# Two encoder layers on eight cores: PSUM banks handed to the input tiles in another order, Toeplitz rows built between tiles 11 and 12, products of ones at the start of TensorE, and attention scores that alternate between the key heads

**Profile.** How to read it: one execution, slowest core, us unless ns; L and a number is a source line. 1 busy time by engine, 2 the same in 40 slices (tenths; PEclk the granted TensorE clock), 3 DMA queues, 4 the chain that set the end, 5 groups by cost and what they waited for, 6 DMA issues and landing times.

```text
span 514.7 us, 8680 instructions; the slowest of 8 cores (504.6 to 514.7 us)
## 1 busy us (share of the span) xinstructions
PE 445.0 (86%) x3446; PEld 359.6 (70%) x3446; DVE 298.3 (58%) x622; ACT 180.6 (35%) x375; POOL 116.1 (23%) x82
## 2 busy tenths in 40 slices
PE   3898893999398729977999999999989999999891
PEld 2676472888386616555759566777769999999891
DVE  3665974368995046959823674432376577554543
ACT  3434166531332023212327454322144343442520
POOL 2300010011010000000000023211007887877720
PEclk9999996999699858979899997999989999999996
DMA  8993796120639883494485706979671844662002
GB/s 241 327 311 123 213 318 217 62 103 2 248 101 220 211 240 100 155 316 155 168 303 214 292 24 209 338 220 313 236 272 47 319 167 167 189 188 74 2 0 83
DMA packets 37804, 96.33 MB, mean 187 GB/s; under 512 B 5220, under 2 KB 16516, under 8 KB 37636
## 3 DMA queue, kind: packets, MB, share of 16 engines
q1 hardware_dynamic: 30624, 89.26, 52.8%
q10 hardware_dynamic: 7140, 6.52, 4.3%
HBM read 90.22 MB, written 5.55 MB: 186 GB/s over the span
## 4 chain that ended last, share of the span: by engine, by line
PE 66%; DMA 12%; SPq 6%; DVE 5%; issue 4%; ACT 2%; POOL 2%; ACTq 1%; POOLq 0%; DVEq 0%
PE banks L769 16%; PE banks L601 11%; PE banks L602 10%; PE banks L603 10%; DMA raw<-in_ada 7%; SPq L498 5%; PE banks L708 4%; DMA raw<-in_nat 4%; PE banks L990 3%; PE banks L567 3%; PE banks L837 2%; ACTq L1185 1%; POOL pair L1453 1%; DMA raw<-in_dense 1%; PE banks L682 1%
## 5 line engine op out<-in xcount | busy, mean ns | idle before, releaser
L1453 POOL TENSOR_TENSOR pair<-raw,pair 128x1024 fp32r<-128x1024 f32 x25 | 61.8, 2492 | 191.6 <-ACT pair L1054 191.6
L601 PE MATMUL banks<-hh,pair 128*128 128x262 f32 (+1 forms) x320 | 92.3, 288 | 2.5 <-DVE hl L1833 1.4
L603 PE MATMUL banks<-hh,pair 128*128 128x262 f32 (+1 forms) x320 | 91.8, 287 | 0.0
L602 PE MATMUL banks<-hl,pair 128*128 128x262 f32 (+1 forms) x320 | 91.7, 287 | 0.0
L601 PEld LDWEIGHTS banks<-hh,pair 128*128 128x128 f32 x320 | 61.2, 191 | 4.5 <-issue 4.5
L769 PE MATMUL banks<-u_rows,raw 128*128 128x264 f32 (+1 forms) x208 | 61.3, 453 | 1.7 <-ACT u_rows L1080 1.1
L603 PEld LDWEIGHTS banks<-hh,pair 128*128 128x128 f32 x320 | 61.2, 191 | 0.0
L602 PEld LDWEIGHTS banks<-hl,pair 128*128 128x128 f32 x320 | 61.1, 191 | 0.0
L769 PEld LDWEIGHTS banks<-u_rows,raw 128*128 128x128 f32 x208 | 41.9, 206 | 22.2 <-issue 12.4
L601 PE MATMUL banks<-pair,hh 128*128 128x512 f32 x72 | 30.1, 419 | 8.7 <-ACT u_rows L1089 8.7
L1907 DVE SCALAR_TENSOR_TENSOR late<-banks,mod,late 128x6 f32<-128x6 f32 (+2 forms) x32 | 9.9, 350 | 36.9 <-PE banks L769 24.0
(11 more groups left out here) (319 smaller groups left out, 870.4 us busy)
## 6 DMA issues: line engine op xcount, KB each, us to landing
raw<-in_dense SPq DMA_DIRECT2D x48, 512.0 KB, 5.5
raw<-in_ada SPq DMA_DIRECT2D x42, 512.0 KB, 6.9
raw<-in_nat SPq DMA_DIRECT2D x16, 512.0 KB, 6.3
raw<-in_cols SPq DMA_DIRECT2D x9, 512.0 KB, 5.3
coef<-in_dense SPq DMA_DIRECT2D x6, 512.0 KB, 7.1
cos_t<-in_dense SPq DMA_DIRECT2D x6, 512.0 KB, 6.1
sin_t<-in_dense SPq DMA_DIRECT2D x6, 512.0 KB, 4.7
late<-in_fold SPq DMA_DIRECT2D x4, 512.0 KB, 14.1
```

What stands on the lines that cost most here:

```text
L601: pe.matmul(o, ah, bh, start=first_, stop=False)
L602: pe.matmul(o, ah, bl, start=False, stop=False)
L603: return pe.matmul(o, al, bh, start=False, stop=last_)
L1453: pool.tensor_tensor(low, slot(("dense", n)), hi.bitcast(F32), ALU.subtract)\
```

**Starting point.**

| | before |
|---|---|
| time, median of 3 runs | 519.1 us (515.14 to 520.12) |
| profiled execution | 516.49 us, span of its slowest core 514.7 us |
| spans of the other cores | 504.6 to 512.1 us |
| mean granted TensorE clock, die 0 and die 1 | 0.939 and 0.938 |
| TensorE busy | 445.0 us (86%) |
| VectorE, ScalarE, GpSimd busy | 298.3, 180.6, 116.1 us |
| TensorE busy between 170 and 190 us | 7.87 of 20 us, granted clock 0.76 |
| DMA moved | 96.33 MB, 187 GB/s on average |

**Computes.**

```python
def trunk(x, c, ...):
    for layer in range(2):
        mod = c @ w_ada[layer] + b_ada[layer]
        shift, scale, gate = split(mod)
        h = rms_norm(x, norm_g[layer]) * (1.0 + scale) + shift
        if layer == 0:
            q, k, v, g_a, u, g_s = split(h @ w_in_even)
            q, k = rope(q, pos), rope(k, pos)
            o_a = attention(q, k, v)       # 8 heads of 64, 2 key heads, 128 frames back, learned sinks
            o_s, hT = ssm_branch(u, h0, ...)   # complex diagonal states, then GELU and a GLU
            out = concat([o_a * silu(g_a), o_s * silu(g_s)]) @ w_out_even
        else:
            b_g, c_g, hv, g_c = split(h @ w_in_odd)
            yc = short_conv(c_g * hv, conv_w)
            out = (silu(g_c) * b_g * yc) @ w_out_odd
        x = x + gate * out
    return rms_norm(x, final_g)

def ssm_branch(u, h0, ...):                # f32, 32 groups of 16 channels, 64 states each
    abar = exp(dt * a);  bb = (abar - 1) / a * b
    h[t] = abar * h[t - 1] + bb @ u[t]     # over all 2048 frames
    y = real(c @ h) + d * u
    a, gl = split(gelu(y) @ w_glu + b_glu)
    return a * sigmoid(gl), h[-1]
```

**Patch.** The sample block leaves the ring of slots: it gets memory of its own in `late` and is loaded once the bias row is done, and its sums move ahead of chunk states 0. The banks of tiles 4, 5 and 6 are held for four uses. TensorE starts with six products of ones, and has one more after the first turn; the conditioning pairs 4 and 5 move into the loop, and pair 7 and the turn of part 1 each stand one tile later. VectorE's powers of C move ahead of tiles 9 to 11, TensorE's Toeplitz rows move from behind tile 12 to behind tile 11, chunk states 1 move behind tile 12, and ScalarE's and VectorE's parts follow. The scores of a query tile are computed for pairs 0 and 2 together, then 1 and 3, and within a step the products alternate between the two banks and so between key head 0 (rows 0 to 63) and key head 1 (rows 64 to 127).

```diff
@@ -87,9 +89,10 @@
     nat = 0
     for t in range(7, NTILE):
         n = 4 if t == 7 else 2 if t < 10 else 1
-        seq += [("nat", i) for i in range(nat, nat + n)] + [("samp", 0)] * (t == 11) + [("cols", t)]
+        seq += [("nat", i) for i in range(nat, nat + n)]  + [("cols", t)]
         nat += n
     seq += [("nat", i) for i in range(nat, NTILE)]
+    seq.insert(seq.index(("cols", 10)), ("samp", 0))
     ada = 16
     for name in DENSE:
         if name in ("q2", "gs0"):
@@ -113,7 +116,7 @@
     more = [HOME0 + 2, HOME0 + 3, HOME0 + 4]
     wide_ring = []
     for n, what in enumerate(LOADS):
-        if what[0] in ("fold", "bc"):
+        if what[0] in ("fold", "bc", "samp"):
             continue
         if what[0] == "cols" and what[1] in WIDE:
             s = NRAW + WIDE.index(what[1])
...
@@ -151,7 +154,7 @@
 VTILES = [(1, 2), (2, 3), (0, 1), (5, 4)]
 
 
-HOLD = {f"u{t}": 2 * KT + FIRST for t in range(FIRST)} | {"u8": 14, "u9": 5}
+HOLD = {f"u{t}": 2 * KT + FIRST for t in range(FIRST)} | {"u4": 4, "u5": 4, "u6": 4, "u8": 14, "u9": 5}
 
 
 def order():
...
@@ -176,14 +179,14 @@
     for k in range(KT):
         uses += [(f"ac{k}", ("ada_copied", k + 1)), (f"as{k}", ("gscale_set", k + 1))]
     uses += frames(4, 5, 6) + [("brow", ("bias_set", 1))] + frames(7) + [("bsum", ("bias_step", 4))] + powers(0, 1, 2, 3)
-    uses += frames(8) + powers(4, 5, 6, 7) + halves(0, 0) + frames(9) + halves(0, 1) + frames(10) + states(0)
-    uses += frames(11) + [("nc0", ("mean", 1))] + states(1) + frames(12) + [(f"tz{g}", ("kt_set", g + 1)) for g in range(2)]
+    uses += frames(8) + powers(4, 5, 6, 7) + halves(0, 0) + frames(9) + halves(0, 1) + frames(10) + [("nc0", ("mean", 1))] + states(0)
+    uses += frames(11) + [(f"tz{g}", ("kt_set", g + 1)) for g in range(2)] + frames(12) + states(1)
     uses += frames(13, 14, 15) + inputs(1) + [("v", ("v_copied", 1))]
     uses += [("su", ("su_out", 1)), ("vt", ("v_ready", 1)), ("vs", ("v_ready", 2))] + states(2)
     uses += [("k", ("cos_part", 1)), ("q0", ("cos_part", 2)), ("q1", ("cos_part", 3)), ("uts", ("us_turned", 1))]
     uses += states(3)
     uses += [("q2", ("cos_part", 4)), ("q3", ("cos_part", 5))] + [(f"ga{i}", ("gate", i + 1)) for i in range(4)]
-    scores = lambda t: [(f"s{t}_{j}", ("exped", 4 * t + j + 1)) for j in range(4)]
+    scores = lambda t: [(f"s{t}_{j}", ("exped", 4 * t + n + 1)) for n, j in enumerate(PAIRS)]
     uses += scores(0) + [(f"y{a}", ("gelu", 2 * a + 2)) for a in range(4)]
     for t in range(4):
         uses.append((f"gs{t}", ("gate", 5 + t)))
...
@@ -247,6 +250,7 @@
         late = sb("late", [P, 4608])
         fold_w = late[:, 0:4 * SLOT].rearrange("p (i n) -> p i n", i=4)
         xw = late[:, 0:KT * W].rearrange("p (k n) -> p k n", k=KT)
+        samp = late[:, 3 * SLOT:3 * SLOT + KT * (W - PCOLS)]
         H = late[:, 0:GROUPS * NY].rearrange("p (g n) -> p g n", g=GROUPS)
         q = late[:, GROUPS * NY:GROUPS * NY + 4 * N].rearrange("p (i n) -> p i n", i=4)
         x = late[:, GROUPS * NY + 4 * N:GROUPS * NY + 4 * N + KT * N].rearrange("p (k n) -> p k n", k=KT)
...
@@ -478,8 +482,6 @@
                     sp.wait_ge(E["x_split"], i + 1)
                 elif kind == "nat":
                     sp.wait_ge(E["nat_squared"], i + 1)
-                elif kind == "samp":
-                    sp.wait_ge(*filled("nc0"))
                 elif kind == "dense" and i < NWHOLE:
                     sp.wait_ge(*done_with(DENSE[i]))
                 elif kind == "dense":
@@ -520,6 +522,10 @@
                     sp.dma_start(ident[:, :], t_in["ident"]).then_inc(E["ident_loaded"], 16)
                     for dst, src in ((d_in[:, :], t_in["d"]), (tail[:, :, :, :], t_in["conv0"])):
                         sp.dma_start(dst, src).then_inc(E["const_loaded"], 16)
+                    continue
+                if kind == "samp":
+                    sp.wait_ge(*filled("brow"))
+                    sp.dma_start(samp, t_in["samp"]).then_inc(E["samp_loaded"], 16)
                     continue
                 before = AT[kind, i][2]
                 if before:
@@ -533,8 +539,7 @@
                 else:
                     sp.wait_ge(E["k_stored" if kind == "intra" else "c_stored"], 16 * (4 * L if kind == "intra" else 4))
                     src = scratch[0 if kind == "intra" else 1][:, SLOT * i:SLOT * (i + 1)]
-                to = slot((kind, i))
-                sp.dma_start(to[:, 0:KT * (W - PCOLS)] if kind == "samp" else to, src).then_inc(loaded((kind, i))[0], 16)
+                sp.dma_start(slot((kind, i)), src).then_inc(loaded((kind, i))[0], 16)
                 if (kind, i) == ("nat", 15):
                     store_toeplitz()
                 elif (kind, i) == ("dense", INDEX["c1"]):
...
@@ -576,6 +581,11 @@
                     mm = pe.matmul(ada_bank[:, 4 * m:4 * m + 4], ada_rows[part][:, P * m:P * m + P], v("sel"),
                                    start=True, stop=True, skip_group_check=True)
                 mm.then_inc(E["ada_turned"], 1)
+
+            def warm(n):
+
+                for _ in range(n):
+                    pe.matmul(ada_bank[:, 0:P], ones[:, :], ones[:, :], start=True, stop=True)
 
             def ada_first(k):
 
...
@@ -824,19 +834,22 @@
 
             def scores(t):
                 c0, nq = TILES[t]
-                for j in range(4):
-                    o = take(pe, f"s{t}_{j}")
-                    if t < 2:
-                        pe.matmul(o[:, :], mask_q[:, :], mask_k[:, t, :], start=True, stop=False,
-                                  skip_group_check=True)
+                for first_, second in (PAIRS[0:2], PAIRS[2:4]):
+                    both = {j: take(pe, f"s{t}_{j}") for j in (first_, second)}
+                    for o in both.values():
+                        if t < 2:
+                            pe.matmul(o[:, :], mask_q[:, :], mask_k[:, t, :], start=True, stop=False,
+                                      skip_group_check=True)
                     for a in range(2):
-                        h = 2 * j + a
-                        rows = slice(HD * (h // HPK), HD * (h // HPK) + HD)
-                        for at, keys in key_pieces(t, rows):
-                            n = keys.shape[-1]
-                            mm = pe.matmul(o[0:nq, 256 * a + at:256 * a + at + n], q[rows, h % HPK, c0:c0 + nq],
-                                           keys, start=t >= 2, stop=True, skip_group_check=True)
-                    mm.then_inc(fills(f"s{t}_{j}"), 1)
+                        for j, o in both.items():
+                            h = 2 * j + a
+                            rows = slice(HD * (h // HPK), HD * (h // HPK) + HD)
+                            for at, keys in key_pieces(t, rows):
+                                n = keys.shape[-1]
+                                mm = pe.matmul(o[0:nq, 256 * a + at:256 * a + at + n], q[rows, h % HPK, c0:c0 + nq],
+                                               keys, start=t >= 2, stop=True, skip_group_check=True)
+                            if a:
+                                mm.then_inc(fills(f"s{t}_{j}"), 1)
 
             def key_rows(t):
                 return (FIRST_KEYS[t], KEYS[t] - FIRST_KEYS[t])
...
@@ -868,10 +881,12 @@
                                        start=(kt == 0), stop=(kt == 1))
                 mm.then_inc(fills(f"o{t}"), 1)
 
+            pe.wait_ge(E["filled"], 5)
+            warm(WARM)
             pe.wait_ge(E["vec_loaded"], 16)
-            pe.wait_ge(E["filled"], 5)
             ada_first(0)
             first_turn(0)
+            warm(1)
             ada_first(1)
             first_turn(1)
             for k in range(KT):
@@ -882,14 +897,14 @@
                         frames_step(t, kk)
                 if k < KT - 2:
                     first_turn(k + 2)
-            ada_pair(4)
-            ada_pair(5)
+                else:
+                    ada_pair(k - 2)
             frames_tile(4)
             ada_pair(6)
+            frames_tile(5)
             ada_pair(7)
-            frames_tile(5)
+            frames_tile(6)
             ada_turn(1)
-            frames_tile(6)
             bias_row()
             frames_tile(7)
             bias_sum()
@@ -902,12 +917,12 @@
             frames_tile(9)
             turn_inputs(0, range(4, 8))
             frames_tile(10)
+            sample_sums()
             chunk_states(0)
             frames_tile(11)
-            sample_sums()
+            toeplitz_rows()
+            frames_tile(12)
             chunk_states(1)
-            frames_tile(12)
-            toeplitz_rows()
             frames_tile(13)
             frames_tile(14)
             own_rows()
...
@@ -1056,9 +1071,8 @@
 
             def square_sample():
 
-                act.wait_ge(*loaded(("samp", 0)))
-                y = slot(("samp", 0))[:, 0:KT * (W - PCOLS)]
-                act.activation(y, y, ACT.Square).then_inc(E["squared"], 1)
+                act.wait_ge(E["samp_loaded"], 16)
```

(58 more changed lines are left out.)

**Outcome.** The kernel now needs 3.3% less time.

The changed kernel takes 500.39 us (median of 4 runs, 499.15 to 502.88) where the kernel before, in the same series, takes 517.95 us (515.14 to 520.12). The ratio is 0.967, with a 95% interval of 0.9607 to 0.9733: 17.6 us faster. The forecast was 495 us within 485 to 507. Each ratio is taken against the kernel before in the same series; its time differs by up to 2 us between the series, so a difference between two experiments is known no better than that.

The account below looks back on a forecast made before the run. The prediction took TensorE to be held by transfers in the input tiles, the Toeplitz store being the largest term, and by score products of 64 rows. 519 - 20 (store) - 4 (scores) = 495 us, range 485 to 507.

Parts of the forecast that it names:

- main cause: Toeplitz store ahead of the value projection: starts at about 137 instead of 157.1 us, 20 us gained, both smaller input-tile gains included.
- The early part: Input tiles: tile 7 runs in its 8.7 us wait, later conditioning products push natural tiles back 4 us; 2 to 3 us.
- The free ring: Sample block in its own memory removes SyncE's 108.3 to 128.3 us pause and TensorE's 8.6 us wait; within the 20 us.
- The scores: Attention scores, 265 to 309 us: heads alternating between row halves may overlap, at best 6 us, 4 us taken.
- The products of ones: At the start: they fall in the wait for the first weights and give nothing.
- The way to the other side: VectorE's early powers starve TensorE, store contends with remaining loads, eating all 20 us and more: 524 us; slower by over 1% 0.02.

**Why the prediction was right, and where its terms were off.**

The forecast was 495 us within 485 to 507; 500.39 us was measured, 17.6 us saved where 24 were forecast. Direction and main cause held; several terms did not. That they add up to so small an error is in part luck: moving the conditioning products later cost some 10 us that were not seen, and the new bank order gave 6 to 8 us where 2 to 3 were counted for both together.

**The main cause held.** Most of the 17.6 us comes from the earlier Toeplitz store. Its 32 transfers are issued one after the other, VectorE may not scale the core's own frames into the same memory until the last has landed, and the value projection waits for VectorE. VectorE stood 22.0 us for these transfers before and stands 12.4 us after. On the slowest cores the store starts at 140.51 us instead of 157.05, and the projection at 177.2 instead of 191.2. The part that makes the rows early does most of it: put alone into the kernel before, it made it 12 us faster (ratio 0.9774), with the store 8.3 us earlier on the median core and the tiles ending 3.3 us later. TensorE's wait ahead of the projection fell from 11.3 us to 1.4 us there and to 3.3 us in the changed kernel. The chain of work that ended last, in the changed kernel, still runs through the store:

```profile
167.59 0.73 SPq L500
168.37 4.68 DMA ssm_scratch<-ts
173.07 1.60 DVE ts L1836 x4
```

**The size of that term was too large.** I put 20 us on it, from a store start at 137 us with loads that no longer pause. It starts at 140.5 us, and that leaves 14.0 us at the value projection on the slowest cores, 13.2 us on the median core. The loads do still pause, for 11 us before 130.4 us, because VectorE works on the chunk states before it makes the low half that frees a slot. ScalarE copies the rows only behind the tile that comes then, and two more tiles stand ahead of the store in SyncE's queue: the rows are complete at 138.5 us and the store starts 2.0 us later. From its start to the projection the cores need 33.9 us in both kernels (median of each core's own distance); the slowest core needs 36.7 instead of 34.1 us.

**The early part was mis-sized.** I took the new bank order and the later conditioning products together as a gain of 2 to 3 us. They are two large effects of opposite sign. Without the bank order the changed kernel took 508.79 us: it is worth 6 to 8 us, about what the 8.7 us wait of tile 7 for tile 4's bank in the kernel before said. With the conditioning pairs and the turn behind them where they stood, it took 489.93 us: their move costs 10 to 12 us. I had seen that the later pair 7 holds up the loads of natural tiles, and put 4 us on it. I had not seen that ScalarE and VectorE gather its result before they prepare tile 6, so that tile 6 starts 5.0 us later (74.7 against 69.7 us) and tile 7 8.0 us later. Together, tile 8 starts 2.1 us later than before the change instead of earlier.

**The free ring gave little alone, and its share in the whole is open.** I named the 8.6 us wait behind the sample block's slot as removed, which it was. But moving the block out of the ring alone gave 3 us (ratio 0.9943): tile 12 started 10 us earlier, and TensorE then waited 12.1 us ahead of the value projection, since VectorE's and ScalarE's own orders let the store start only 2.2 us earlier. With the rows early it may well be worth more, since the sums of the sample then stand in the chain up to the store. With the rows early alone the store starts at 144.8 us on the median core. Putting back the bank order in the changed kernel moved it by 6.1 us and putting back the conditioning products by 9.7 us the other way, which leads from 144.8 to 148.4 us. The changed kernel's store starts at 139.0: an estimate of 9.4 us for the sample block, if the effects add up. No run took the block alone out of the changed kernel.

**The scores were about right in mechanism, unresolved in time.** I expected products of 64 rows that alternate between the halves to overlap, and took 4 us. Eight products take 1.13 us where four took it, so the overlap is complete. The page TensorEngine Tiling (Array Packing) of the Trainium skill, section Overview, gives up to a factor of 2 for a contraction of at most 64; this trace agrees with 2. Between the first score and layer 1 it leaves 2.9 us (111.8 us against 114.7 us with the old order), and the four kernels with the new order and the four with the old do not overlap there. In the time of the kernel it cannot be told from nothing: ratio 0.9672 with the old order, 0.967 with the new.

**The products of ones gave nothing**, as expected: without them 499.54 and 497.75 us, and the granted clock is 1.00 in the first 26 us.

**The way to the other side did not come.** The risk named for a slower kernel was that VectorE's powers of C, now ahead of tiles 9 to 11, starve TensorE. With the Toeplitz part moved alone, tile 12 started at 137.4 us, 1.9 us earlier than before. VectorE did become a limit later on, as said of the store's start above, and tile 14 waits for it for 3.0 us in the changed kernel.

**What to carry to other kernels.**

A series of small stores whose memory is written again is a deadline: move its start, by moving whatever makes its data, even at the cost of a few microseconds in the tiles beside it, and follow every engine's own order up to it. That pays until the wait behind the store is used up, here 11.3 us down to 1.4. A freed slot or an ended wait is worth only what the next wait does not take back: freed alone, the slot gave 3 of 8.6 us. Before moving a producer later "because its load is late", list who reads its result and who takes its slot; here that move cost some 10 us in a kernel that still came out 17.6 us faster.

**What the runs showed of the hardware.**

- A series of small stores holds its queue far longer than its bytes suggest: 32 stores of 64 KB kept SyncE's queue 27.2 us before and 28.6 us after, 0.85 to 0.89 us each (27.23 and 28.57 divided by 32), where loads of 512 KB with nothing to wait for took 0.33 to 0.43 us each. One store lands a median 5.0 us after its issue. The page DMA: Bandwidth & Descriptors of the Trainium skill, section Issuing engines are not separate DMA queues, says that the time a sequencer takes to initiate a DMA is usually small beside the DMA itself. For one store the trace agrees, 0.89 against 5.0 us; for the series it is the 28.6 us of the queue that set when the last store lands. Whether issue itself takes that long or the queue is pushed back by full DMA engines (83% busy from 150 to 170 us in the changed kernel) was not separated.
- The wait ahead of tile 7 in the kernel before, 8.7 us of idle TensorE up to 85.5 us, cost more than that, as TensorE's timeline there shows:

```profile
87.84 0.63 PE L603 MATMUL banks<-pair,hl 128*128 128x512 f32 x1
88.27 0.63 PE L601 MATMUL banks<-pair,hh 128*128 128x512 f32 x1
...
92.06 0.39 PE L602 MATMUL banks<-pair,hh 128*128 128x512 f32 x1
92.28 0.40 PE L603 MATMUL banks<-pair,hl 128*128 128x512 f32 x1
```

After the idle stretch the products start 0.43 us apart (88.27 less 87.84), later 0.22 us apart, for the same 512 columns: TensorE's clock at its levels of 1.2 and 2.4 GHz. Fourteen products run at the slower pace, which costs about 3 us (an estimate, 14 times 0.21). The mean granted clock from 78 to 91 us is 0.62 there and 0.87 in the changed kernel, whose slow stretch stands in tile 6 instead, again behind a wait (3.7 us).
